# One transpose per pass in the expert loop, and expert weights with other rows on each partition

## The edit

Gate and up matrices are loaded so that partition p holds rows 8p to 8p+7, one run of 16 KB in memory (before: eight runs of 2 KB, rows p, 128+p, and so on). To match, `turn_job` takes every eighth column of the gathered rows. Each column tile of `gate_up` now streams 128 gate columns and the same 128 up columns, so gate and up of one hidden unit stand in the same PSUM row. ScalarE takes silu from there, VectorE multiplies by the up half into SBUF, one transpose turns the 128 x 128 product, and VectorE copies it out for `down`. The order of TensorE's work is kept; silu(2) comes ahead of `act_rows`, multiply(2) ahead of `dve_rows`.

```diff
--- before.py
+++ after.py
@@ -168,9 +168,9 @@
 
         xg = [part(arena, QF + 1024 * i, D) for i in range(2)]
         xgT = [part(arena, QF + 2048 + 768 * i, KD, CAP) for i in range(2)]
-        gu = [part(arena, QF + 3584 + 256 * q, 256) for q in range(PASSES)]
-        hs = [part(arena, BQ + 128 * q, 2, 2 * ROWS) for q in range(PASSES)]
-        hid = [part(arena, BQ + 384 + 128 * q, 2, 2 * ROWS) for q in range(PASSES)]
+        hrow = [part(arena, QF + 3584 + 128 * q, P) for q in range(PASSES)]
+        hs = [part(arena, BQ + 128 * q, P) for q in range(PASSES)]
+        hid = [part(arena, BQ + 384 + 128 * q, P) for q in range(PASSES)]
         yj = [[part(arena, BQ + 768 + 768 * i + 256 * q, DQ) for q in range(PASSES)] for i in range(2)]
         onehots = part(arena, BQ + 3072, 2, NT, NE)
         gate2 = [part(arena, BQ + 4096 + 1024 * i, D) for i in range(2)]
@@ -278,7 +278,7 @@
             "hid_ready", "job_y_copied")
         gu_mm = [sem(f"gate_up_done{i}") for i in range(2)]
         dn_mm = [sem(f"down_done{i}") for i in range(2)]
-        gu_ev, hid_mm = S_("gate_up_copied", "gate_up_turned")
+        hid_mm, ht_r = S_("hidden_rows_turned", "hidden_columns_ready")
         g_in2 = [sem(f"gathered{i}") for i in range(2)]
         sc2 = [sem(f"scattered{i}") for i in range(2)]
         s0_in2 = [sem(f"state_in{i}") for i in range(2)]
@@ -329,10 +329,6 @@
 
         def unit_of(v):
             return v // NL * (NL + 1) + v % NL + 1
-
-        def turned_gu(q):
-
-            return ps[4 + q % 2][:, 0:256].rearrange("p (c s) -> p c s", c=2)
 
         HALVES = (slice(0, T // 2), slice(T // 2, T))
         in_units = []
@@ -439,9 +435,9 @@
                     load_pages(sp, what)
 
             def job_weights(j, e, par):
-                for c, w in enumerate((w_gate, w_up, w_down)):
-                    s_ = 3 * par + c
-                    yield s_, w[0, bass.ds(e, 1)].rearrange("o (k p) n -> p (o k) n", p=P)
+                for c, w in enumerate((w_gate, w_up)):
+                    yield 3 * par + c, w[0, bass.ds(e, 1)].rearrange("o (p k) n -> p (o k n)", p=P)
+                yield 3 * par + 2, w_down[0, bass.ds(e, 1)].rearrange("o (k p) n -> p (o k) n", p=P)
 
             for s_ in range(4):
                 sp.wait_ge(used[s_], used0[s_])
@@ -451,8 +447,7 @@
                 for s_, src in job_weights(None, e, par):
                     if done is not None:
                         sp.wait_ge((gu_mm if s_ % 3 < 2 else dn_mm)[par], done * PASSES)
-                    sp.dma_start(slot_view(s_, 8 if s_ % 3 < 2 else 4, 512 if s_ % 3 < 2 else D), src)\
-                        .then_inc(fill[s_], 16)
+                    sp.dma_start(ring[s_] if s_ % 3 < 2 else slot_view(s_, 4, D), src).then_inc(fill[s_], 16)
 
             job_load(0, 0, None)
             sp.wait_ge(bc_r, 4)
@@ -902,10 +897,10 @@
                 n = j * PASSES
 
                 def silu(q):
-                    act.wait_ge(hid_mm, n + (q + 1))
-                    if done is not None or q:
-                        act.wait_ge(hd, n + q)
-                    act.activation(hs[q], turned_gu(q)[:, :, 0:2 * ROWS], ACT.Silu).then_inc(sl, 1)
+                    act.wait_ge(gu_mm[par], q + 1 if done is None else done * PASSES + (q + 1))
+                    if par or done is not None:
+                        act.wait_ge(hd, n + (q - 2))
+                    act.activation(hs[q], ps[2 + q % 2][:, 0:P], ACT.Silu).then_inc(sl, 1)
 
                 def take_y(q):
                     act.wait_ge(dn_mm[par], q + 1 if done is None else done * PASSES + (q + 1))
@@ -915,9 +910,9 @@
 
                 silu(0)
                 silu(1)
+                silu(2)
                 act_rows(j + 1, nxt)
                 take_y(0)
-                silu(2)
                 take_y(1)
                 take_y(2)
 
@@ -1455,7 +1450,7 @@
                 pe.wait_ge(xtA, j)
                 pe.wait_ge(xtD, j)
                 for k in range(KD):
-                    ins = TR(ps[k // 4][:, (k % 4) * CAP:(k % 4 + 1) * CAP], xg[par][0:CAP, k * P:(k + 1) * P], ident[0:CAP, 0:CAP])
+                    ins = TR(ps[k // 4][:, (k % 4) * CAP:(k % 4 + 1) * CAP], xg[par][0:CAP, k:D:KD], ident[0:CAP, 0:CAP])
                 ins.then_inc(xt2, 1)
 
             def pe_job(j, par, i, nxt, arrived, first=False):
@@ -1469,36 +1464,32 @@
                         pe.wait_ge(xtA, j + 1)
                         pe.wait_ge(xtD, j + 1)
                     if q == 2 or not first:
-                        pe.wait_ge(gu_ev, n + (0, -1, 1)[q])
+                        pe.wait_ge(hd, n + (0, -1, 1)[q])
+                    w = part(arena, ringA + 3 * par * CHUNK, 2, 8, 512)
                     for k in range(KD):
                         for m in range(4):
-                            w = slot_view(3 * par + m // 2, 8, 512)
                             ins = MM(ps[2 + q % 2][ROWS * m:ROWS * m + ROWS, 0:256], xgT[par][:, k, ROWS * q:ROWS * q + ROWS],
-                                     w[:, k, 256 * (m % 2):256 * (m % 2) + 256], start=(k == 0), stop=(k == KD - 1))
+                                     w[:, :, k, P * m:P * m + P], start=(k == 0), stop=(k == KD - 1))
                     ins.then_inc(gu_mm[par], 1)
 
                 def turn(q):
-                    pe.wait_ge(gu_ev, n + (q + 1))
+                    pe.wait_ge(hd, n + (q + 1))
                     if not first or q == 2:
-                        pe.wait_ge(hd, n + (q - 1) if q else n)
-                    for c in range(2):
-                        ins = TR(turned_gu(q)[:, c, :], gu[q][:, c * P:(c + 1) * P], ident)
-                    ins.then_inc(hid_mm, 1)
+                        pe.wait_ge(ht_r, n + (0, -1, 1)[q])
+                    TR(ps[4 + q % 2][:, 0:P], hrow[q], ident).then_inc(hid_mm, 1)
 
                 def down(q):
                     s_ = 3 * par + 2
                     if q == 0:
                         pe.wait_ge(fill[s_], i * 16 + (fill0[s_] + 16))
-                    pe.wait_ge(hd, n + (q + 1))
+                    pe.wait_ge(ht_r, n + (q + 1))
                     if q == 2 or not first:
                         pe.wait_ge(yA, n + (0, -1, 1)[q])
                     w = slot_view(s_, 4, D)
-                    for half in range(2):
-                        for c in range(2):
-                            for m in range(4):
-                                ins = MM(ps[6 + q % 2][ROWS * m:ROWS * m + ROWS, 0:256],
-                                         hid[q][:, c, ROWS * half:ROWS * half + ROWS], w[:, 2 * half + c, DQ * m:DQ * m + DQ],
-                                         start=(half == 0 and c == 0), stop=(half == 1 and c == 1), skip_group_check=True)
+                    for k in range(4):
+                        for m in range(4):
+                            ins = MM(ps[6 + q % 2][ROWS * m:ROWS * m + ROWS, 0:256], hid[q][:, ROWS * k:ROWS * k + ROWS],
+                                     w[:, k, DQ * m:DQ * m + DQ], start=(k == 0), stop=(k == 3))
                     ins.then_inc(dn_mm[par], 1)
 
                 gate_up(0)
@@ -2138,25 +2129,25 @@
             def dve_job(j, par, nxt, done=None):
                 n = j * PASSES
 
-                def take_gate_up(q):
-                    v.wait_ge(gu_mm[par], q + 1 if done is None else done * PASSES + (q + 1))
-                    if done is not None or par:
-                        v.wait_ge(hid_mm, n + (q - 2))
-                    CP(gu[q], ps[2 + q % 2][:, 0:256]).then_inc(gu_ev, 1)
-
                 def multiply(q):
                     v.wait_ge(sl, n + (q + 1))
                     if par or done is not None:
+                        v.wait_ge(hid_mm, n + (q - 2))
+                    TT(hrow[q], hs[q], ps[2 + q % 2][:, P:2 * P], ALU.mult).then_inc(hd, 1)
+
+                def take_hidden(q):
+                    v.wait_ge(hid_mm, n + (q + 1))
+                    if par or done is not None:
                         v.wait_ge(yA, n + (q - 2))
-                    TT(hid[q], hs[q], turned_gu(q)[:, :, 2 * ROWS:4 * ROWS], ALU.mult).then_inc(hd, 1)
-
-                take_gate_up(0)
-                take_gate_up(1)
+                    CP(hid[q], ps[4 + q % 2][:, 0:P]).then_inc(ht_r, 1)
+
                 multiply(0)
-                take_gate_up(2)
+                take_hidden(0)
                 multiply(1)
+                take_hidden(1)
+                multiply(2)
                 dve_rows(j + 1, nxt)
-                multiply(2)
+                take_hidden(2)
 
             dve_rows(0, 0)
             dve_job(0, 0, 1)
```

## What the kernel has to compute

```python
def _hier_moe(x, w_group, b_group, w_er, b_er, w_gate, w_up, w_down):
    ...
    def run_block(args):
        tok, e = args
        xb = x[tok]
        hid = jax.nn.silu(xb @ w_gate[e]) * (xb @ w_up[e])
        return hid @ w_down[e]
    ...
```

## The kernel as it stood

| what | value |
|---|---|
| median of 3 runs | 1594.55 us (1592.3 to 1600.57) |
| span of the profiled execution | 1590.5 us |
| TensorE products busy | 1451.1 us, 91% of the span |
| expert loop | from about 960 to 1550 us, one job every 17.72 us |
| TensorE products busy, 1000 to 1500 us | 100%, granted clock 1.00 |
| VectorE / ScalarE busy in a job | about 2.7 us / 2.4 us |
| DMA, 1000 to 1540 us | 363 GB/s; slices between 340 and 393 until the last |

### Its profile

The page is one execution under the profiler, slowest core; times in us unless marked ns, Lnnn a source line. Parts: engine busy times, 40 slices in busy tenths (PEclk is TensorE's granted clock), DMA queues, the critical chain, the costliest instruction groups (busy, mean ns, idle before and its releaser), DMA issues.

```text
span 1590.5 us, 39377 instructions
## 1 busy us (share of the span) xinstructions
PE 1451.1 (91%) x16324; PEld 941.0 (59%) x16324; DVE 479.3 (30%) x1045; ACT 378.9 (24%) x933; POOL 276.0 (17%) x352
## 2 busy tenths in 40 slices
PE   4899999977888889799999968999999999999995
PEld 3675555565566666667774544555555555555551
DVE  1103666654675241520112362111111111111113
ACT  3112225432424442520001221111111111111113
POOL 0000224622021000002000001232222222222223
PEclk8899999985789999999999978999999999999997
DMA  9774111123019988877200085999999999999944
GB/s 340 277 265 159 53 54 54 54 80 91 1 38 312 315 267 268 261 247 268 51 15 1 27 329 205 353 380 380 367 347 371 370 380 366 382 375 379 367 163 178
DMA packets 188145, 365.37 MB, mean 230 GB/s; under 512 B 13899, under 2 KB 55117, under 8 KB 187478
## 3 DMA queue, kind: packets, MB, share of 16 engines
q1 hardware_dynamic: 175414, 342.41, 60.3%
q0 software_dynamic: 12640, 21.71, 4.9%
HBM read 358.53 MB, written 22.41 MB: 240 GB/s over the span
## 4 chain that ended last, share of the span: by engine, by line
PE 85%; DVE 5%; ACT 3%; issue 2%; DVEq 2%; DMA 1%; ACTq 1%; POOL 0%; SPq 0%; POOLq 0%
PE bank L1476 22%; PE bank L1499 11%; PE bank L1021 9%; PE bank L1199 4%; PE bank L1014 4%; PE bank L1323 4%; PE bank L1365 3%; PE bank L1485 2%; PE bank L1334 2%; PE bank L1203 2%; PE bank L1290 2%; PE bank L1053 2%; PE bank L1220 2%; PE bank L1458 1%; PE bank L971 1%
## 5 line engine op out<-in xcount | busy, mean ns | idle before, releaser
L1476 PE MATMUL bank<-arena 128*32 128x256 f32 x6336 | 356.8, 381 | 1.5 <-DVE arena L2136 0.8
L1476 PEld LDWEIGHTS bank<-arena 128*32 128x32 f32 x6336 | 203.6, 110 | 138.5 <-issue 9.6
L1499 PE MATMUL bank<-arena 128*32 128x256 f32 x3168 | 184.6, 381 | 0.0
L2145 DVE COPY arena<-bank 128x256 f32<-128x256 f32 x99 | 42.0, 425 | 416.3 <-PE bank L1476 416.3
L608 POOL DMA_INDIRECT y_rows<-arena,cur_s x99 | 98.5, 995 | 280.1 <-issue 177.7
L1021 PE MATMUL bank<-arena 128*128 128x512 f32 x320 | 141.2, 595 | 0.0
L1499 PEld LDWEIGHTS bank<-arena 128*32 128x32 f32 x3168 | 96.0, 110 | 66.1 <-issue 5.5
L908 ACT ACTIVATE arena<-bank 128x128 f32<-128x128 f32 x99 | 27.4, 277 | 350.5 <-PE bank L1485 350.5
L1021 PEld LDWEIGHTS bank<-arena 128*128 128x128 f32 x320 | 59.4, 190 | 68.5 <-issue 67.9
L521 POOL TENSOR_TENSOR arena<-arena 128x512 f32<-128x512 f32 (+1 forms) x28 | 44.2, 1580 | 198.1 <-ACT arena L691 196.7
L1220 PE MATMUL bank<-cst,arena 128*128 128x128 f32 x512 | 62.2, 279 | 12.3 <-DVE arena L1861 4.8
(11 more groups left out here) (352 smaller groups left out, 1797.6 us busy)
## 6 DMA issues: line engine op xcount, KB each, us to landing
arena<-in_w_gate_dram SPq DMA_DIRECT2D x33, 2048.0 KB, 10.8
arena<-in_w_up_dram SPq DMA_DIRECT2D x33, 2048.0 KB, 15.8
arena<-in_w_down_dram SPq DMA_DIRECT2D x33, 2048.0 KB, 16.6
arena<-in_cache_k_dram SPq DMA_DIRECT2D x128, 256.0 KB, 3.9
arena<-in_cache_v_dram SPq DMA_DIRECT2D x128, 256.0 KB, 3.6
arena<-in_w_ada_dram SPq DMA_DIRECT2D x12, 2048.0 KB, 10.7
arena<-in_w_in_dram SPq DMA_DIRECT2D x9, 2048.0 KB, 9.0
arena<-in_w_in_dram SPq DMA_DIRECT2D x16, 256.0 KB, 6.2
```

The lines of the kernel that those rows point to most:

```text
L1476: ins = MM(ps[2 + q % 2][ROWS * m:ROWS * m + ROWS, 0:256], xgT[par][:, k, ROWS * q:ROWS * q + ROWS], w[:, k, 256 * (m % 2):256 * (m % 2) + ...
L1499: ins = MM(ps[6 + q % 2][ROWS * m:ROWS * m + ROWS, 0:256], hid[q][:, c, ROWS * half:ROWS * half + ROWS], w[:, 2 * half + c, DQ * m:DQ * m ...
L2145: CP(gu[q], ps[2 + q % 2][:, 0:256]).then_inc(gu_ev, 1)
```

## Expected

The prediction took TensorE to bound the expert loop, with VectorE and ScalarE in its shadow. From 1594.5 us it took 12 us for transposes and gave 1 us back for stepped loads: 1584 us, range 1575 to 1606.

## Measured

Run time went up by 0.93%.

| | before | changed |
|---|---|---|
| median, us | 1593.63 (4 runs) | 1611.52 (4 runs, 1604.71 to 1613.8) |
| span of the profiled execution, us | 1590.5 | 1611.9 |
| first to last down product (TensorE), us | 976.4 to 1549.9, 573.5 | 973.6 to 1572.1, 598.5 |
| TensorE products busy, whole span, us | 1451.1 | 1451.5 |

The medians lie 18 us apart. The ratio is 1.0093, 95% interval 1.0064 to 1.0123, which is 10 to 20 us: slower, clear of the noise. The loop grew by 25.0 us between the two profiled executions; what lies ahead of it was 2.8 us shorter in the one of after.

What follows compares the result with a forecast made beforehand.

Steps and rivals of the forecast that it cites:

- The step that failed: Expert weight loads in the loop: with 8 us spare, longer runs were claimed to buy nothing; counted as zero.
- 8 us to spare: Up matrix in the expert loop: used about 24 us after issue, landing after 15.9 us, so 8 us spare.
- Transposes removed: One of two 128-wide TensorE transposes per pass goes: 0.11 to 0.14 us each, 11 to 14 us in all.
- The stepped weight loads: Gathered rows loaded as TensorE weights with column step eight: 0 to 0.2 us more per job, 1 us in the sum.
- The rival named: Stepped loads at half speed, no longer hidden: 0.7 us more per job, 1606 us; slower by over 0.5% given 0.20.

## Afterwards

### Why the prediction was wrong

The forecast was 1584 us (range 1575 to 1606): 12 us saved by leaving out one transpose per pass, 1 us given back by weight loads with a column step, and nothing for the longer runs of the expert loads. Measured were 1611.52 us against 1593.63, ratio 1.0093.

**Main cause.** Loads in runs of 16 KB delay the scatters, GpSimd's small stores of each job's results; both go through the same DMA engines. GpSimd also gathers the input rows of a job. Twice per job it copies indices and drains, and then stands still until its transfers have landed: in every kernel measured here the next gather started about 1 us after the last scatter had landed. That chain went from 16.7 us (7.7 from gather to first scatter, 3.6 for three scatters back to back, 5.4 until the next gather) to 18.05 and 19.61 us in the two jobs read, because the last part grew from 5.4 to 8 us; the mean over the loop was 19.2 us. That is more than TensorE's 17.6 us, and TensorE then waited 19.6 us for gathered rows. Three results show it: with the 16 KB runs kept but the gathered rows turned without a column step the kernel took 1612.41 us; with the same rows on each partition but in runs of 2 KB or 4 KB it took 1587.45 and 1585.63 us; with the 16 KB runs and the step kept and one of GpSimd's two drains taken out, 1590.66 us.

The Trainium skill, DMA: Bandwidth & Descriptors, Queues, rings and completion order, says that an engine goes round its queues and drains a whole packet of one before it switches. By that rule small transfers wait longer behind larger packets. The scatters agree: they took 5.5 us with 2 KB runs, 6.0 with 4 KB and 7.3 with 16 KB (6.7 in the kernel with one drain). The gathers don't: they took 7.1, 6.2 and 6.8 us (5.0 with one drain). No run here shows the switching itself, so why the scatters land later stays open; that they do, with nothing changed but the length of the runs, is shown.

**The step that failed** is the one on the loads: the weights had 8 us to spare, so longer runs were put at zero. In its place the runs showed 29 us lost in the loop. The step is true for the weights in 16 KB runs, which even landed earlier (12.9 us for 15.9). But the loads were weighed only by their own landing, not by what else is in the queues. The trace of before had the warning: GpSimd's index copies stood 5 to 6 us ahead of each gather and scatter, and its chain had 1 us of slack in a job of 17.72 us. The prediction said that TensorE was the bound and only VectorE and ScalarE ran beside it; it did not look at GpSimd, whose busy share was 17% of the span.

**Transposes removed: right for TensorE's own work.** The prediction gave 0.11 to 0.14 us for each transpose left out, one in each of 99 passes. A turn takes 0.26 us for 0.37, so 0.11 us, 99 times 10.9 us.

**The stepped weight loads: mis-sized.** The gathered rows are loaded into TensorE as weights with a column step of eight. The estimate was 0 to 0.2 us per job, and 1 us in the sum. The load takes 206 ns for 143, eight stepped transposes 0.87 us for 0.66. That is 0.21 us per job, for 34 jobs turned 7.1 us, nearly two thirds of what the transposes gave. The Trainium skill, SBUF — State Buffer, in its section Door 1: The DMA port swizzle, says that reads which touch a new 16-byte line each time pay a penalty. Float32 columns eight apart are 32 bytes apart, and the trace agrees, with 206 ns for 143.

**The rival named** (stepped loads at half speed, 1606 us) came near the time by another mechanism; that the range ends near the measured time is luck. The loads took 206 ns for 143, far from twice, and with the step and one transpose but 2 KB runs the kernel took 1590.89 us. Its price of 0.7 us per job was also low for its own condition: eight loads of twice 143 ns that hide behind nothing would take 2.3 us in place of the 0.66 us measured.

**The sum as measured.** TensorE's own work changes by -10.9 + 7.1 = -3.8 us. The kernels with the step and without waits show it: from the first to the last down product they take 569.3 to 569.4 us for 573.5. In the changed kernel this stretch takes 598.5 us, 29 us more than without waits. TensorE's products are busy for 578.3 us of it and idle for 20.2 us; with one drain taken out, the same work keeps TensorE busy for 568.7 us and idle for 0.6 us. So of the 29 us some 19.6 are waiting, and 9.6 are the same work going slower. After some of the waits the clock fell. Stretches of the changed kernel around such a wait (from:to, length; busy us and count of PE, PEld, DVE, ACT, POOL; granted clock, DMA share, GB/s):

```profile
1148.80:1150.30 1.50, 0.01 (x1) 0.01 (x1) 0.48 (x2) 0.09 (x1) 0.00 (x0) 1.00 0.88 167
...
1152.30:1154.30 2.00, 2.00 (x24) 0.98 (x20) 0.00 (x0) 0.00 (x0) 1.42 (x2) 0.50 0.97 418
1154.30:1156.30 2.00, 2.00 (x36) 0.95 (x29) 0.29 (x1) 0.38 (x1) 0.76 (x2) 0.98 1.05 445
```

TensorE sat idle for 1.5 us, then ran at a granted clock of 0.50, the 1.2 GHz level, until about 1154 us (1.00 from 1156 us on); the down pass there took 3.31 us in place of 1.93. In all, the down products were busy for 189.4 us, before 184.6; that is half of the 9.6 us, and the rest was not taken apart. So a late gather can cost more than its wait.

**What stays open.** With one transpose per pass as the only change left (2 KB runs, no column step) the kernel should have taken 11 us less than before, but took 1590.32 us against 1592.55, a difference within the noise. Its jobs ran at 17.39 us first and at 18.2 us later, when TensorE waited for weights in 2 KB runs, whose landing had grown from 15.9 to 21.5 us. So for 2 KB runs the prediction's 8 us to spare were gone as well. The same loads kept up with 17.60 us per job in the kernel with the step. Why they fell behind by more than the difference wasn't tried. Nor is the time of these kernels set by the loop alone: the first down product came between 973.5 and 980.3 us in the profiled executions, so a few us between two medians say nothing of the loop.

### What to carry to other kernels

The shape of bulk loads can decide the pace of an engine that doesn't wait for them. Before making one engine faster or changing the shape of bulk loads, work out the period of every other chain per iteration, including engines that are hardly busy: drains and landing times count there, not busy time. Bulk runs are a compromise: here 4 KB landed the weights earlier than 2 KB did and delayed the scatters by 0.5 us, while 16 KB delayed them by 1.8 us (1.2 us in the kernel with one drain). Where index copies need a drain, putting them together ahead of one can pay: here it brought the changed kernel from 1611.52 to 1590.66 us.

### What the runs showed of the hardware

- The weight load of a 96 x 128 float32 tile with a column step of eight took 206 ns, without a step 143 ns; back to back, eight transposes took 0.87 and 0.66 us.
- Bulk loads of 2 MB landed earlier with longer runs (the up matrix after 16.8, 13.8 and 12.9 us with 2, 4 and 16 KB), while scatters beside them landed later (5.5, 6.0 and 7.3 us). Gathers did not (7.1, 6.2 and 6.8 us).
- After a drain, GpSimd's next transfer started about 1 us after its last one had landed, in every kernel: from the last scatter to the next gather it took 6.5 us before, 8.9 us in the changed kernel and 7.1 us with one drain, and these scatters landed after 5.7, 7.9 and 6.1 us (medians, 1020 to 1500 us).
- A wait of 1.5 us on TensorE was followed by some 3 us at a granted clock of 0.50, the 1.2 GHz level; another as long (1.46 us, ended at 1397 us) was followed by a down pass of the usual 1.93 us.
